# A limited rate of expert row tiles and a re-timed VectorE order in the second pass of a conv, attention and PEER block

### What does this kernel compute?

```python
a = rmsnorm(h);  z = a @ w_in            # conv GLU | q | k | v | gate logits
y_C = silu(layernorm(causal_conv31(zc_a * sigmoid(zc_g)))) @ w_conv_out
y_A = sliding_window_attention(q, k, v, sinks) @ w_attn_out   # 16 heads, window 128
h = h + (sigmoid(g_C) * y_C + sigmoid(g_A) * y_A) @ w_out
xn = rmsnorm(h)
s = (xn @ w_q) . sub_keys                # 8 heads x 2 halves x 128 keys
top 16 of each half, top 16 of their 256 sums -> idx, gates = softmax
hid = <peer_u[idx], xn>                  # 128 rows of 2048 per token
h = h + sum_k gelu(hid_k) * gate_k * peer_v[idx_k]
out = rmsnorm(h)
```

### What was edited?

`until` gets a budget of row tiles: 2.8 for each planned weight unit (10.37 us for `g2`), of which at most 20 are carried over; without budget it puts in no row tile. The planned times change too. A convolution tap is put at 0.614 us in place of 0.504 us. In `g2` attention visits are 0.6 us longer and 2 us later, and all that follows is moved by a `late`, which a layer norm step raises. In the query units (`pq`) each ranking step is planned at 9.2 us in place of 11.84 us and one unit later, so that the plan has 2.64 us open in each step; row tiles come in there by `until`. `choose(1, ...)`, which had waited in the order for all `u_row`s of block 0, now waits only until block 0's own `choose`s are in the order; for that, `tops` has two buffers.

```diff
+ROWS_PER_UNIT = 2.8
+CARRY = 20.0
+VISIT_US = 0.6
+LAG_US = 2.0
...
-        tops = sb("tops", [P, PH, TOPK])
+        tops = sb("tops", [P, 2, PH, TOPK])
...
             def until(t):
-                nonlocal turns
+                nonlocal turns, budget, upto
+                budget = min(budget, CARRY) + max(0.0, ROWS_PER_UNIT * (t - upto) / g2.unit_us)
+                upto = max(upto, t)
                 while clock < t:
                     turns += 1
-                    if (turns % 5 and step_taps()) or step_rows() or step_taps():
+                    before = used
+                    if (turns % 5 and step_taps()) or (budget > 0 and step_rows()) or step_taps():
+                        budget -= used - before
                         continue
                     break
...
-                    yield (g.t + 100) / 960
+                    yield (g.t + 205) / 960
...
-                per = us / g.visits
+                per = us / g.visits + VISIT_US * g.n
                 for w in range(visits_of(g)):
-                    t = U_GLU * us + (w + 1) * per
+                    t = U_GLU * us + (w + 1) * per + LAG_US * g.n
...
+                late = visits_of(g) * per - 16 * us + LAG_US * g.n
...
-                            dense_op(u * us - 0.6 * us, 8 * fast + g.t / 150)
+                            dense_op(late + u * us - 0.6 * us, 8 * fast + g.t / 150)
+                            late += us * 0.6
...
-                        t = us * (U_OUT + 2 * og + 1 + (m + 1) / g.nb)
+                        t = late + us * (U_OUT + 2 * og + 1 + (m + 1) / g.nb)
...
-                    t = us * (U_PQ + 2 * it + 3)
+                    t = late + us * (U_PQ + 2 * it + 4)
                     if g.n:
                         until(t)
                     for b in range(2):
                         rank(g, 2 * it + b, 2 + b)
-                    dense_op(t, 12 * g.nb * 0.29 + 1.4)
+                    dense_op(t, 9.2)
                     if g.n:
-                        while passed < 0:
+                        while heads_of_0 < PH:
                             step_rows()
                         choose(1, it)
                         chosen = it + 1
                         dense_op(t, 8.9)
```

More of the change, by code:

```diff
@@ L42 @@
 HG = 4
-HEAD_STEPS = 14
+ROWS_PER_UNIT = 2.8
+CARRY = 20.0
+VISIT_US = 0.6
+LAG_US = 2.0
 SLOPES = [float(np.float32(np.power(np.float32(2.0), np.float32(-8.0 * (h + 1) / NQ)))) for h in range(NQ)]
@@ L655, in choose @@
                 heads.did(v.max_index(sumi[:, 8:16], sumv[:, 8:16], cand2[:, :]))
-                heads.did(v.tensor_copy(tops[:, h, :], sumv[:, :]))
+                heads.did(v.tensor_copy(tops[:, m % 2, h, :], sumv[:, :]))
                 heads.wait()
@@ L674, in gate_shift @@
             def gate_shift(m):
-                gate_steps.did(v.tensor_copy(rs[:, 0, :], tops[:, :, 0]))
+                top = tops[:, m % 2, :, :]
+                gate_steps.did(v.tensor_copy(rs[:, 0, :], top[:, :, 0]))
                 gate_steps.wait()
-                v.tensor_tensor(tops[:, :, :], tops[:, :, :], rs[:, 0, :].unsqueeze(2).to_broadcast([P, PH, TOPK]),
-                                ALU.subtract).then_inc(sub_ready, 1)
+                v.tensor_tensor(top, top, rs[:, 0, :].unsqueeze(2).to_broadcast([P, PH, TOPK]), ALU.subtract)\
+                 .then_inc(sub_ready, 1)
             def gate_norm(m):
                 v.wait_ge(gexp_done, m + 1)
-                gate_steps.did(v.tensor_reduce(rs[:, 0, :], tops[:, :, :], AX.X, ALU.add))
+                gate_steps.did(v.tensor_reduce(rs[:, 0, :], tops[:, m % 2, :, :], AX.X, ALU.add))
                 gate_steps.wait()
@@ L685, in gate_norm @@
                 gate_steps.wait()
-                v.tensor_tensor(gates[:, :].rearrange("p (h k) -> p h k", h=PH), tops[:, :, :],
+                v.tensor_tensor(gates[:, :].rearrange("p (h k) -> p h k", h=PH), tops[:, m % 2, :, :],
                                 rs[:, 1, :].unsqueeze(2).to_broadcast([P, PH, TOPK]), ALU.mult).then_inc(gate_step, 1)
@@ L692, in h_of @@
                 return g.h[:, bi, :]
+            used = 0
+            budget = 0.0
+            upto = 0.0
             def u_row(m, n):
+                nonlocal used
+                used += 1
                 s, before = row_slot(m, 0, n)
@@ L726, in _ @@
             chosen = 0
-            passed = -1
+            heads_of_0 = 1
             ended = -1
@@ L734, in block_rows @@
             def block_rows(m):
-                nonlocal passed, ended
+                nonlocal heads_of_0, ended
                 g, bi = of_block(m)
@@ L754, in block_rows @@
                         choose(0, h + 1)
+                        heads_of_0 = h + 2
                         if h + 1 == PH - 1:
@@ L776, in block_rows @@
                 v.wait_ge(hact_ready, m + 1)
-                passed = m
                 yield 0.3
@@ L954, in dense @@
             def dense(g):
-                nonlocal here, taps, clock, chosen
+                nonlocal here, taps, clock, chosen, upto
                 here = ("q",)
-                us, fast = g.unit_us, g.t / 960 + 0.16
+                us, fast, late = g.unit_us, g.t / 960 + 0.2, 0.0
                 glu_ok = [False] * 4
                 taps = all_taps(g, glu_ok)
-                clock = 0.0
+                clock = upto = 0.0
                 if g.n == 0:
@@ L998, in dense @@
                         if branch and (what, it) == ("gate", 0):
-                            until(u * us - 0.6 * us)
+                            until(late + u * us - 0.6 * us)
                             layer_norm(g, 1)
@@ L1002, in dense @@
                         elif branch and (what, it) == ("gate", 1):
-                            until(u * us - 0.6 * us)
+                            until(late + u * us - 0.6 * us)
                             layer_norm(g, 2)
-                            dense_op(u * us - 0.6 * us, 8 * fast + g.t / 150)
+                            dense_op(late + u * us - 0.6 * us, 8 * fast + g.t / 150)
+                            late += us * 0.6
                         elif what == "branch":
-                            until(u * us)
+                            until(late + u * us)
                             products(g, branch, it)
-                            dense_op(u * us, (4 if branch else 2) * fast)
+                            dense_op(late + u * us, (4 if branch else 2) * fast)
                             if branch and g.n == 0 and it == 3:
@@ L1119, in gexp @@
                 act.wait_ge(sub_ready, m + 1)
-                act.activation(tops[:, :, :], tops[:, :, :], ACT.Exp).then_inc(gexp_done, 1)
+                act.activation(tops[:, m % 2, :, :], tops[:, m % 2, :, :], ACT.Exp).then_inc(gexp_done, 1)
             def gelu(m):
```

### What does the profiler show before the change?

One profiled execution on the slowest core, in us unless ns is written; L12 is line 12 of the kernel. 1 busy time (PEld: TensorE's weight loads), 2 busy tenths in 40 slices (PEclk: granted clock), 3 DMA queues, 4 the chain that ended last, 5 costly groups with the idle time before them and its releaser, 6 DMA issues.

```text
span 3657.5 us, 23429 instructions
## 1 busy us (share of the span) xinstructions
PE 2164.2 (59%) x8363; PEld 1367.5 (37%) x8363; DVE 2809.3 (77%) x3528; ACT 266.8 (7%) x597; POOL 971.8 (27%) x1032
## 2 busy tenths in 40 slices
PE   8998899999999879898000255500035550003665
PEld 7987865655555548665000122200012220001221
DVE  2711387678986868666999988899998889998776
ACT  2111102320020000100000000000000000000000
POOL 0000021011212323200333333333333334333332
PEclk9999999999999989999555577755567775556777
DMA  8887899468889999951899999999999999999998
GB/s 278 251 290 232 274 365 358 161 226 289 301 324 358 409 408 412 409 195 58 355 428 427 427 427 427 427 416 427 428 416 427 427 427 411 427 427 428 427 427 341
DMA packets 371603, 1314.54 MB, mean 359 GB/s; under 512 B 20208, under 2 KB 237600, under 8 KB 238624
## 3 DMA queue, kind: packets, MB, share of 16 engines
q0 software_dynamic: 147456, 1073.81, 70.8%
q1 hardware_dynamic: 113792, 128.10, 10.6%
q10 hardware_dynamic: 110240, 111.16, 9.4%
HBM read 1308.79 MB, written 4.19 MB: 359 GB/s over the span
## 4 chain that ended last, share of the span: by engine, by line
DMA 41%; PE 39%; DVE 16%; issue 2%; POOL 1%; ACT 1%; SPq 0%; DVEq 0%; POOLq 0%; ACTq 0%
PE PS L333 30%; DMA ring<-in_peer_u,idx 17%; DMA ring<-in_peer_v,idx 17%; DVE ring L697 7%; DVE PS L708 5%; PE PS L550 5%; DMA raw<-in_w_in 5%; PE PS L472 2%; DMA B<-in_x 1%; POOL ring L1310 1%; PE PS L316 1%; DMA raw<-in_peer_w_q 0%; PE PS L375 0%; PE PS L405 0%; PE PS L390 0%
## 5 line engine op out<-in xcount | busy, mean ns | idle before, releaser
L550 PE MATMUL PS<-ring,O 128*128 128x512 f32 x768 | 559.6, 896 | 1358.6 <-DMA ring<-in_peer_v,idx 1358.6
L697 DVE SCALAR_TENSOR_TENSOR ring<-ring,PS 128x2048 f32<-128x2048 f32 x512 | 1161.2, 2286 | 61.4 <-DMA ring<-in_peer_u,idx 41.3
L708 DVE SCALAR_TENSOR_TENSOR PS<-ring,hact,PS 128x2048 f32<-128x2048 f32 x412 | 970.2, 2355 | 244.0 <-DMA ring<-in_peer_v,idx 193.2
L1310 POOL DMA_INDIRECT ring<-in_peer_u,idx x512 | 491.3, 960 | 1730.9 <-DVE ring L697 1186.9
L550 PEld LDWEIGHTS PS<-ring,O 128*128 128x128 f32 x768 | 214.2, 293 | 1703.4 <-DMA ring<-in_peer_v,idx 1441.7
L1310 POOL DMA_INDIRECT ring<-in_peer_v,idx x512 | 479.5, 936 | 925.2 <-DVE PS L708 420.4
L333 PE MATMUL PS<-B,raw 128*128 128x384 f32 x1856 | 618.8, 492 | 25.7 <-DMA raw<-in_w_in 25.2
L333 PEld LDWEIGHTS PS<-B,raw 128*128 128x128 f32 x1856 | 352.3, 192 | 274.0 <-DMA raw<-in_w_in 27.3
L333 PE MATMUL PS<-ring,raw 128*128 128x128 f32 x2880 | 335.0, 279 | 23.5 <-DMA raw<-in_w_in 10.5
L333 PEld LDWEIGHTS PS<-ring,raw 128*128 128x128 f32 x2880 | 330.0, 195 | 27.1 <-DMA raw<-in_w_in 11.6
L472 PE MATMUL PS<-raw,A 128*128 128x256 f32 x768 | 174.4, 390 | 24.3 <-DVEq L1024 21.2
(11 more groups left out here) (217 smaller groups left out, 1145.3 us busy)
## 6 DMA issues: line engine op xcount, KB each, us to landing
raw<-in_w_in ACTq DMA_DIRECT2D x58, 1024.0 KB, 8.6
raw<-in_w_in SPq DMA_DIRECT2D x58, 1024.0 KB, 7.1
raw<-in_w_out SPq DMA_DIRECT2D x16, 1024.0 KB, 10.7
raw<-in_w_out ACTq DMA_DIRECT2D x16, 1024.0 KB, 13.9
raw<-in_peer_w_q SPq DMA_DIRECT2D x16, 1024.0 KB, 5.6
raw<-in_peer_w_q ACTq DMA_DIRECT2D x16, 1024.0 KB, 5.5
raw<-in_w_attn_out SPq DMA_DIRECT2D x8, 1024.0 KB, 8.2
raw<-in_w_attn_out ACTq DMA_DIRECT2D x8, 1024.0 KB, 6.6
```

Of the source, the lines that this page charges most:

```text
L550: ins = pe.matmul(PS[:, b, :], diag[:, j % DG, :], ring[:, s, b * 512:(b + 1) * 512], start=j == 0, stop=j == HK // VP - 1)
L697: v.scalar_tensor_tensor(out=ring[:, s, :], in0=ring[:, s, :], scalar=1.0, in1=xy, op0=ALU.mult, op1=ALU.mult, accum_out=hid[:, n:n + 1]). ...
L708: v.scalar_tensor_tensor(out=xy, in0=ring[:, s, :], scalar=hact[:, n:n + 1], in1=xy, op0=ALU.mult, op1=ALU.add).then_inc(slot_used[s], 1)
L1310: pool.indirect_dma_start(ring[:, s, :], None, table[0], bass.IndirectOffsetOnAxis(idx[:, m, n:n + 1], 0)).then_inc(gathered[s], 16)
```

### What were the times without the change?

| what | value |
|---|---|
| median of 3 runs | 3659.58 us (3659.05 to 3665.07) |
| profiled execution | 3659.32 us, span 3657.5 us |
| DVE busy | 2809.3 us (77%) |
| PE busy | 2164.2 us (59%) |
| POOL busy | 971.8 us (27%) |
| ACT busy | 266.8 us (7%) |
| DMA | 1314.54 MB, mean 359 GB/s |
| of it gathers, queue 0 | 1073.81 MB |

### Faster or slower?

Change in run time: -0.97%.

The changed kernel takes 3625.45 us (median of 3 runs, 3625.06 to 3626.43) against 3659.58 us before: a ratio of 0.9903, 95% interval 0.988 to 0.9925, or 34 us less.

What follows compares the result with a forecast made beforehand. DMA was taken to bound the tail, and TensorE's weight units, starved by a full DMA, the second pass. 3660 - 45 (pass end) - 5 (early block 1) = 3610 us, range 3580 to 3652 us.

Steps and rivals of the forecast that it cites:

- Two limits: Behind the second pass the DMA limits, 2.45 us a row tile; within it TensorE's weight units should.
- The place of the gain: Second pass, 1200 to 1400 us: DMA full, TensorE busy only 82.8 and 79.5 of 100 us; most idle time goes.
- 3.4 row tiles a unit: Second pass before: with 1 MB of weights 4.4 tiles, 10.8 us of DMA per planned unit of 10.37 us.
- 2.8 tiles a unit: Second pass after: with the weights 3.8 tiles, 9.3 us of DMA a unit, so weights arrive in time.
- The size of the gain: End of the second pass: 45 us earlier, as input reload and normalizing keep some of 54 us of gaps.
- gaps of 54 us in three stretches: TensorE's idle time in the second pass: 17.2 + 20.5 + 16.5 us lost.
- an early start of block 1: Tail: keeps its 768 row tiles, about 0 us, perhaps 10 us gained by this; 5 us in the sum.
- Row tiles only move: Block 0's 256 tiles are used up just about at the end of the second pass; the tail keeps 768.
- some 240: Block 0's row tiles counted in the plan as used by the query units, of about 256.
- two in each of the 8 ranking steps: Query units: two row tiles (4.8 us) fit into waits of about 6 us for each ranking.
- The way to a slower kernel: Budget and carry limit leave 40 block-0 tiles for the tail, 98 us against 45: about 3710 us; slower 0.09.

### Why was the prediction right in time and wrong in one of its steps?

**What set the time.** The main cause of the 34 us is that the second pass ends 34.9 us earlier (last scores at 1689.9 us, 1724.8 us before) while all 256 row tiles of block 0 are still used within it. It ends earlier mainly because 41 and not 57 gathers are put among VectorE's adds of the out projection, so that TensorE's waits for these adds fell from 30.5 to 10.7 us. In all kernels that were run but one, the time is, within 2 us, that of the kernel before timed beside it, plus the shift of the last scores, plus 2.45 us (the ring's turn of 17.17 us, for 7 row tiles) for each row tile of block 0 that is left over when the second pass ends, or minus it for each row tile of block 1 that is done ahead. All in us but the tiles:

| kernel | shift of the last scores | tiles ahead (+), left over (-) | sum | measured |
|---|---|---|---|---|
| the change | -34.9 | 0 | -34.9 | -34.1 |
| its planned times without the limit | -3.1 | +7 | -20.3 | -27.0 |
| the limit alone | -27.9 | -16 | +11.3 | +10.9 |
| limit and room in the query units | -26.7 | -5 | -14.4 | -13.4 |
| order as before, half gathers | -24.3 | 0 | -24.3 | -26.2 |
| room in the query units alone | +1.9 | +7 | -15.3 | -17.2 |
| the change without that room | -32.1 | -9 | -10.0 | -11.4 |

"Room in the query units" is the part of the change that plans the ranking steps shorter and later. The second row is the exception, by 7 us. Its last scores are those of the profiled run, which took 3639.85 us, the longest of four with a median of 3635.47 us; its span was 19.5 us below that of before, which fits the sum. So the difference is likely spread between runs, but this is not shown.

**Two limits, right.** The prediction took the tail as DMA-bound at 2.45 us a row tile, and the second pass as the only place where the end can move. Both hold: the tail's ring of 7 slots turns in 17.19 us after, 17.17 us before.

**The place of the gain, wrong.** The prediction expected weight units to be starved from 1200 to 1400 us because of 3.4 row tiles a unit, and to be relieved by 2.8. The units were starved, but they stayed so. In the mixing units of the convolution branch, which TensorE works on up to 1326 us, VectorE uses 87 row tiles before and 89 after. TensorE's waits for `w_in` between 560 and 1760 us, before and after:

```profile
PE PS L333 <- DMA raw<-in_w_in: 25.2, 6, 8.2
```

```profile
PE PS L336 <- DMA raw<-in_w_in: 22.7, 8, 8.6
```

The step that failed is to take 2.8 tiles a unit as the rate there and to leave out what the limit carries over: the 24 units allow 24 x 2.8 = 67 tiles, and the 20 that the budget brings along from units that used fewer make 87, and `late` makes the plan of these units a little longer. With the limit taken out, the changed order has the same 89. The limit binds almost only in the out projection, where it takes the tiles among VectorE's adds from 57 to 41 in 16 units. With the 16 MB of weights 57 tiles are 73 x 2.45 = 179 us of DMA against 16 x 10.37 = 166 us of units; 41 are 57 x 2.45 = 140 us. Before, the adds stood in VectorE's order behind row tiles whose gathers had not landed (DMA full at 411 GB/s from 1360 to 1500 us, VectorE waiting 27.6 us for gathers), and TensorE waited for the banks that the adds free (21.2 us) and for the last add (9.3 us). With the change it waits 10.2 and 0.5 us. With the order before kept and only the bytes of block 0's last 64 v row gathers halved, the waits fell to 11.3 and 2.2 us and the kernel to 3636.24 us from 3662.45 us, though VectorE was busier (131.8 for 117.9 us of 140). That shows the gathers' bytes as the cause, and not VectorE's own time; for the `w_out` weights themselves TensorE waited only 1.4 us.

The Trainium skill says on its page "PSUM — Partial Sum Buffer", section "Engine vs sequencer instructions", that VectorE's queue is strictly first in, first out; the trace agrees, since adds of 0.34 us waited behind row tiles whose data were late. The Trainium skill gives, on its page "DMA: Bandwidth & Descriptors", section "Where 436 GB/s comes from", 435.2 GB/s for the 16 SBUF ports; the full slices of the tail, 427 to 428 GB/s, lie just below. The same section of the Trainium skill has about 358 GB/s bind a transfer from HBM to SBUF; these slices are read from HBM by one core and stand above it, and here the measurement decides.

**The size of the gain, too large by a third, and near in part by luck.** The prediction counted 45 us off the end of the pass, from gaps of 54 us in three stretches; it was 34.9 us. Of the gaps from 1200 to 1400 us (37.7 us) 25.4 us are still there, with 4 us more between 1100 and 1200 us. Two of the three stretches, 1300 to 1400 and 1500 to 1600 us, hold the out projection's stalls, which the prediction did not name; that they went, where the starved units' gaps stayed, is luck. Of the 34.9 us, 7.5 us were gained before the out projection: with the new planned times TensorE no longer waits 6.4 us for a product in the last mixing units of the convolution branch, in all three kernels that have them; in the five with the old ones it waits 4.8 to 7.0 us. 17.2 us were gained between the first and the last matmul of the out projection: 11.0 us of waits for adds, 1.1 us of waits for weights, and 5.0 us because the matmuls themselves took 169.4 us in place of 174.4 us, at a granted clock of 0.98 in place of 0.94 (1360 to 1500 us). The other 10 us lie behind it, 8.8 of them in the wait for the last add. The error of 10 us in this term and 5 us more for an early start of block 1, which did not come, are the 15 us between 3610 and 3625.45 us.

**Row tiles only move, right, with two sizes off.** The prediction said that block 0's tiles would be used up just about at the end of the pass, so that the tail keeps its 768. The order has none left and none ahead. 239 tiles stand ahead of the query units, where some 240 were counted. The other 17 are spread otherwise than forecast, two in each of the 8 ranking steps: 11 stand ahead of the first ranking, then 2 ahead of the second, 1 ahead of each of the next four, and none ahead of the last two. The two errors cancel.

**The way to a slower kernel, real.** The prediction named tiles held back for the tail as the risk. The limit alone does just that: it gave 27.9 us in the pass and left 16 tiles, 39 us, and the kernel took 3673.3 us against 3662.45 us. The change finds a place for all 16. Against the kernel before, 7 more are used before the out projection, by the new planned times; 9 more are used between the out projection's adds and the last ranking, of which 6 lie between the rankings, in DMA time that was idle (155 GB/s there before). Without the room in the query units the changed kernel took 3650.35 us, 11.4 us below the kernel before in place of 34.1 us. So the limit and the new places belong together: the first ends the stalls, the second keeps what it gives.

### What carries over to other kernels?

In an engine's fixed order, a short operation that frees another engine's buffer waits for the data of everything ahead of it. So fill work is to be budgeted by the DMA's time in that stage, weights included, and not by the engine's own. Count also where the fill work goes that a limit turns away: if it lands in a tail that the DMA bounds, each tile costs its full gather there, so look for a stage with an idle DMA first.

### What did the runs show that was not expected?

A row tile in a query unit costs the pass almost nothing: with only the room in the query units added to the kernel before, seven tiles of block 1 are used there, TensorE was busy for 100 of 100 us from 1600 to 1700 us, the last scores came 1.9 us later, and the kernel took 17.2 us less. This part alone gave half of the change's gain without any limit; inside the change the same part is worth 22.8 us. The new planned times took nothing from the out projection's stalls: with them and no limit TensorE waited 21.7 us for the banks, as before (21.2 us).
